# Spreading 36 DRAM casts over four tiles of layer 0 instead of two, in a recurrent decoder step with a fixed instruction order

**Profile.** How to read it: one execution, slowest core, us unless ns; L and a number is a source line. 1 busy time by engine, 2 the same in 40 slices (tenths; PEclk the granted TensorE clock), 3 DMA queues, 4 the chain that set the end, 5 groups by cost and what they waited for, 6 DMA issues and landing times.

```text
span 2537.7 us, 51345 instructions; the slowest of 8 cores (2516.1 to 2537.7 us)
## 1 busy us (share of the span) xinstructions
PE 2300.4 (91%) x14844; PEld 1232.1 (49%) x14844; DVE 1815.6 (72%) x3323; ACT 1634.1 (64%) x2923; POOL 807.8 (32%) x1010
## 2 busy tenths in 40 slices
...
GB/s 199 158 175 155 110 175 207 207 184 199 212 174 168 199 194 238 220 288 225 143 215 262 228 209 225 218 183 150 133 158 184 150 134 161 179 258 282 306 233 242
DMA packets 123423, 503.79 MB, mean 199 GB/s; under 512 B 13824, under 2 KB 14352, under 8 KB 113936
## 3 DMA queue, kind: packets, MB, share of 16 engines
q1 hardware_dynamic: 101808, 420.04, 51.0%
q0 software_dynamic: 21344, 80.48, 21.4%
...
## 4 chain that ended last, share of the span: by engine, by line
PE 65%; DVE 14%; DMA 8%; issue 6%; ACT 4%; POOL 2%; DVEq 0%; ACTq 0%; POOLq 0%; SPq 0%
PE bank L1204 64%; DVE xc L1975 3%; DMA wf_s<-wbf 3%; DVE xc L1972 2%; DMA wm_s<-wbf 2%; DVE h L1967 1%; DVE Sx L1975 1%; ACT L1549 1%; DVE h L1975 1%; DVE MT L1967 1%; DMA hbx_s<-hin 1%; DMA hbx_s<-hsp 1%; DMA wm_s<-wts 1%; DVEq L720 0%; POOL Y L2388 0%
## 5 line engine op out<-in xcount | busy, mean ns | idle before, releaser
L1204 PE MATMUL bank<-hbx_s,wm_s 128*128 128x512 bf16 (+1 forms) x3040 | 625.5, 355 | 33.8 <-DMA wm_s<-wts 16.4
L1204 PE MATMUL bank<-hbm_s,wf_s 128*128 128x512 bf16 (+1 forms) x2560 | 512.8, 354 | 27.3 <-DMA wf_s<-wbf 7.7
L1204 PE MATMUL bank<-hid_s,wf_s 128*128 128x512 bf16 (+1 forms) x2560 | 498.1, 350 | 13.7 <-DMA wf_s<-wbf 11.7
L1204 PEld LDWEIGHTS bank<-hbx_s,wm_s 128*128 128x128 bf16 x3040 | 279.1, 100 | 312.1 <-issue 57.0
L1549 ACT ACT_TABLE_LOAD x276 | 354.1, 1283 | 98.7 <-PE bank L1204 65.9
L1204 PEld LDWEIGHTS bank<-hbm_s,wf_s 128*128 128x128 bf16 x2560 | 233.6, 100 | 260.2 <-issue 44.3
L1204 PEld LDWEIGHTS bank<-hid_s,wf_s 128*128 128x128 bf16 x2560 | 232.5, 98 | 250.2 <-issue 20.4
L1551 ACT ACTIVATE rl<-bank 128x512 f32<-128x512 f32 (+1 forms) x320 | 167.6, 532 | 145.8 <-PE bank L1204 134.8
L1204 PE MATMUL bank<-yT_s,wm_s 128*128 128x512 bf16 (+1 forms) x1280 | 250.5, 355 | 10.3 <-POOL yT_s L2388 4.9
L1967 DVE TENSOR_TENSOR hid_s<-bank,rl 128x512 bf16<-128x512 f32 (+1 forms) x256 | 148.2, 591 | 107.6 <-ACT rl L1551 103.2
L1975 DVE SCALAR_TENSOR_TENSOR xc<-u,pcol_s,xc 128x512 f32<-128x512 f32 (+2 forms) x288 | 186.0, 646 | 31.1 <-DVE xc L1975 0.5
...
## 6 DMA issues: line engine op xcount, KB each, us to landing
wm_s<-wbf SPq DMA_DIRECT2D x284, 512.0 KB, 6.6
wf_s<-wbf SPq DMA_DIRECT2D x256, 512.0 KB, 6.0
wf_s<-wts POOLq DMA_DIRECT2D x64, 512.0 KB, 9.3
wbf<-wf_s SPq DMA_DIRECT2D x64, 512.0 KB, 9.1
wbf<-wts POOLq DMA_DIRECT2D x36, 512.0 KB, 11.0
wm_s<-wts POOLq DMA_DIRECT2D x26, 512.0 KB, 12.0
wbf<-wm_s SPq DMA_DIRECT2D x26, 512.0 KB, 9.9
...
```

The lines of the kernel that those rows point to most:

```text
L1204: return e.matmul(out, lhsT=lhsT, rhs=rhs, start=start, stop=stop)
```

**Starting point.**

| what | value |
|---|---|
| time, median of 3 runs | 2547.84 us (2542.55 to 2554.14) |
| the profiled execution's own time | 2539.22 us |
| its span (slowest core; all cores 2516.1 to 2537.7) | 2537.7 us |
| TensorE matmul busy | 2300.4 us, 91% |
| VectorE / ScalarE / GpSimd busy | 1815.6 / 1634.1 / 807.8 us |
| GpSimd's DMA queue (q0), share of the 16 DMA engines | 21.4%, 80.48 MB |
| sync's DMA queue (q1), the same | 51.0%, 420.04 MB |
| chain that ended last | TensorE 65%, VectorE 14%, DMA 8%, issue 6%, ScalarE 4% |

**Computes.**

```python
for layer in range(2):
    if layer % 2 == 0:    # layer 0: Mamba-2 SSD heads and RG-LRU blocks side by side
        mixed, states = _even_mixer(h, ...)
    else:                 # layer 1: GLA heads and HGRN2 heads side by side
        mixed, states = _odd_mixer(h, ...)
    h = _layer_norm(ALPHA * h + mixed, ln1_g, ln1_b)
    h = _layer_norm(ALPHA * h + square(relu(h @ w1)) @ w2, ln2_g, ln2_b)
# h: 16 meta tokens + 2048 prompt tokens of a sequence, and 8 tokens each of 16 sample sequences, 1024 channels
# each mixer: one input projection, a chunked recurrence, one output projection; the states are outputs too
```

**Modification.** No instruction is added or taken away. The list of GpSimd places the 36 casts anew. Counted by the first item of each tile's mixer (`cv.0`), the casts stood 1, 15, 20 and 0 in the stretches of the second, third, fourth and fifth tile; they stand 11, 4, 16 and 5 there after. The lists of TensorE, ScalarE, VectorE and the sync queue, the rest of GpSimd's and the bank string are all new as well: neighbouring items change places nearly everywhere, also in tiles that have no cast.

```diff
     "pool": """
...
-cv.2.h lsm.7 cv.2.t1 cv.3.t1 cv.3.h cv.4.t1 cv.4.h cv.5.t1 cv.5.h cv.6.t1 cv.6.h cv.7.t1 cv.7.h cv.8.t1 df.4 s3.0.a df.5 s3.0.z cv.8.h s3.1.a cv.9.t1
...
-df.23 rg2.3.y1 df.24 lsm.1 lsm.3 wc.0 cv.0 cv.1.h wc.1 lsm.5 df.25 wc.2 df.26 lsm.7 ts.0.b cv.1.t1 cv.2.t1 cv.2.h df.27 cv.3.h cv.3.t1 df.28 cv.4.h
-df.29 lsf.1 cv.4.t1 cv.5.t1 cv.5.h df.30 cv.6.h cv.6.t1 lsf.3 df.31 wc.3 wc.4 cv.7.h lsf.5 s3.0.a lsf.7 cv.7.t1 cv.8.t1 cv.8.h cv.9.t1 s3.1.a s3.0.z
...
-rg2.2.y1 rg1.3.m0 wc.34 lsf.3 wc.35 rg2.2.y0 rg2.3.y1 lsf.5 rg2.3.y0 lsf.7 sx.0 cv.0 sx.1 cv.1.h lsm.1 ts.0.b lsm.3 cv.1.t1 cv.2.t1 cv.2.h cv.3.t1
...
+rg1.3.x1 rg2.1.y1 rg1.2.m1 rg2.1.y0 cv.1.h rg1.3.m1 rg1.3.m0 rg2.2.y1 ts.0.b rg2.2.y0 rg2.3.y1 rg2.3.y0 dm.23 dm.24 dm.25 wc.0 lsm.1 lsm.3 lsm.5 lsm.7
+wc.1 cv.1.t1 cv.2.t1 cv.2.h cv.3.h cv.3.t1 cv.4.t1 cv.4.h cv.5.t1 cv.5.h cv.6.t1 cv.6.h cv.7.t1 wc.2 cv.7.h cv.8.t1 df.4 wc.3 s3.0.a s3.0.z df.5
+cv.8.h s3.1.a cv.9.t1 s3.1.z cv.9.h df.6 df.7 df.8 s3.2.a cv.10.t1 s3.2.z s3.3.a s3.3.z wc.4 cv.10.h cv.11.t1 df.9 cv.11.h cv.12.t1 wc.5 df.10 df.11
+s3.4.a s3.4.z cv.12.h cv.13.t1 s3.5.a df.12 s3.5.z wc.6 df.13 cv.13.h df.14 cv.14.t1 wc.7 s3.6.a s3.6.z rg1.0.x0 s3.7.a cv.14.h s3.7.z cv.15.t1 df.15
...
+lsf.3 wc.30 rg2.2.y0 rg2.3.y1 lsf.5 rg2.3.y0 sx.0 lsf.7 sx.1 cv.0 cv.1.h ts.0.b lsm.1 lsm.3 cv.1.t1 cv.2.t1 cv.2.h lsm.5 cv.3.h cv.3.t1 cv.4.t1 bm.0
+sv.0 cv.4.h cv.5.h cv.5.t1 sx.2 wc.31 sv.1 cv.6.h cv.6.t1 cv.7.t1 lsm.7 cv.7.h cv.8.t1 wc.32 s3.0.a s3.0.z sx.3 cv.8.h sx.4 s3.1.a s3.1.z sv.2 cv.9.h
+s3.2.a cv.9.t1 s3.2.z cv.10.t1 sx.5 cv.10.h s3.3.a s3.3.z cv.11.h wc.33 cv.11.t1 bm.1 sv.3 s3.4.a sx.6 cv.12.t1 sv.4 cv.12.h s3.4.z s3.5.a sx.7
+cv.13.h s3.5.z cv.13.t1 wc.34 s3.6.a s3.6.z cv.14.h sv.5 rg1.0.x0 cv.14.t1 s3.7.a s3.7.z rg1.0.x1 cv.15.h sv.6 wc.35 rg1.0.m0 rg1.0.m1 cv.15.t1
```

More of the change, by code:

```diff
@@ L215 @@
[L215 to L222, removed]
@@ new lines @@
+s1.2.g1 cv.6 s2.3.e s1.3.g1 s2.0.u s3.0.y s1.1.x s3.0.i s2.1.u z.2 s3.1.y s1.3.g0 s3.1.i cv.7 s1.4.g0 s1.2.x s1.4.g1 s2.4.e z.3 s2.2.u s1.3.x s3.2.y
+cv.8 s2.3.u s3.2.i s2.5.e s1.5.g0 cv.9 s1.5.g1 s3.3.y z.4 s3.3.i z.5 s1.6.g0 s2.6.e s1.4.x s1.6.g1 s2.4.u cv.10 gn.0 s3.4.y s1.7.g0 cv.11 s3.4.i
+s1.5.x s1.7.g1 cv.12 s2.5.u s3.5.y z.6 cv.13 s3.5.i s1.6.x rg1.0.g0 s2.7.e z.7 rg1.0.g1 s2.6.u s3.6.y rg1.1.g0 cv.14 s3.6.i s1.7.x s2.7.u s3.7.y
+rg1.1.g1 cv.15 rg1.0.r0 rg1.0.i0 s3.7.i cv.16 cv.17 gn.1 rg1.0.i1 rg1.0.r1 rg1.1.r0 rg1.1.i0 rg1.1.i1 rg1.1.r1 cv.18 cv.19 rg1.2.g1 rg1.3.g1 rg1.2.g0
@@ new lines @@
+rg1.2.i0 rg1.2.r0 rg1.2.i1 rg1.2.r1 rg1.3.g0 rg1.3.i0 rg1.3.r0 rg1.3.i1 rg1.3.r1 dt.0 op.0 op.1 op.2 op.3 op.4 op.5 op.6 op.7 lsm.1.x s2.0.e lsm.3.x
+lsm.0 cv.0 lsm.5.x cv.1 s2.1.e dt2.0.t s1.0.g1 lsm.1.s lsm.2 s1.0.g0 lsm.7.x lsm.3.s cv.2 lsm.4 lsm.5.s cv.3 lsm.6 cv.4 cv.5 lsm.7.s dt2.0.e cv.6
+s1.1.g1 z.0 cv.7 bt.0 bt.1 cb.0 z.1 cb.1 s1.1.g0 s1.2.g0 p1.0 p1.1 s2.2.e s1.0.x s1.2.g1 p1.2 s2.0.u s3.0.y s1.1.x p1.3 s3.0.i z.2 s1.3.g0 s2.1.u
+s3.1.y s1.3.g1 s2.3.e p1.4 s3.1.i s1.4.g0 cv.8 p1.5 s1.2.x z.3 p1.6 p1.7 s2.4.e s2.2.u s3.2.y s1.3.x p1.8 s3.2.i p1.9 cv.9 s2.3.u s1.4.g1 s3.3.y
@@ new lines @@
+dt.0 p1.20 p1.21 p1.22 p1.23 op.0 op.1 op.2 op.3 op.4 op.5 p1.24 p1.25 lsm.0 lsm.1.s op.6 lsm.2 lsm.1.x lsm.3.s lsm.3.x s2.0.e op.7 lsm.4 p1.26
+lsm.5.s dt2.0.t lsm.5.x p1.27 p1.28 p1.29 s2.1.e cv.0 p1.30 dt2.0.e lsm.6 cv.1 s1.0.g1 s1.0.g0 lsm.7.s lsm.7.x p1.31 cv.2 bt.0 cv.3 p2.8 p2.9 p2.10
+cv.4 s1.1.g1 p2.11 s1.1.g0 bt.1 cv.5 cb.0 lsf.1.x lsf.0 p2.12 s1.0.x p2.13 lsf.1.s p2.14 s2.0.u s3.0.y s1.1.x lsf.3.x s1.2.g0 lsf.2 s1.2.g1 s3.0.i
+lsf.3.s lsf.5.x cv.6 cb.1 s2.2.e lsf.4 s1.3.g0 cv.7 p2.15 s3.1.y s2.1.u s1.3.g1 cv.8 lsf.5.s lsf.6 s2.3.e z.0 lsf.7.x lsf.7.s s3.1.i p1.0 p1.1 s1.2.x
@@ new lines @@
+z.0 bt.1 lsm.2 lsm.5.x lsm.3.s lsm.4 cb.0 s3.0.i cv.5 lsm.5.s lsm.6 z.1 lsm.7.s sv.2.e cb.1 cv.6 s1.1.g1 lsm.7.x cv.7 s1.0.x s1.1.g0 s1.2.g1 s1.2.g0
+s2.2.e z.2 s1.1.x s2.0.u sv.0.a sv.0.b sv.0.c sv.0.d s2.3.e z.3 s2.1.u s3.0.y sv.1.a sv.1.b sv.1.c sv.1.d s3.1.i s3.1.y p1.0 s3.2.i s1.3.g1 sv.3.e
+s2.4.e p1.1 s1.2.x p1.2 p1.3 s1.3.x s2.2.u sv.2.a sv.2.b sv.2.c s1.3.g0 sv.2.d s2.3.u s3.2.y cv.8 cv.9 s3.3.i s1.4.g0 p1.4 p1.5 s1.4.g1 p1.6 p1.7
+s3.3.y s1.5.g0 s1.5.g1 s1.4.x p1.8 p1.9 gn.0 s1.6.g1 s3.4.y p1.10 s2.5.e sv.3.a sv.3.b sv.4.e cv.10 p1.11 s2.4.u sv.3.c z.4 s2.6.e sv.3.d s1.5.x
@@ new lines @@
+c0b.8.v0 c5.6 c3.7 c2.8.k c2.8.s c0a.10.k p1.16 p1.17 c0b.8.g0 c3.8 p2.6 p2.7 p1.18 p1.19 c4.7 c0b.9.v0 c2.9.k c0a.10.q c5.7 c2.9.s c0a.11.k p1.20
+p1.21 c3.9 p1.22 p1.23 c0b.9.g0 p1.24 p1.25 p1.26 p1.27 c2.10.k c4.8 c0b.10.v0 p1.28 p1.29 c5.8 p1.30 p1.31 c0b.10.g0 c2.10.s c0a.11.q c4.9 c3.10
+c2.11.k c0b.11.g0 c5.9 c0b.11.v0 c4.10 c2.11.s p2.8 p2.9 c5.10 c3.11 c4.11 lsf.0 lsf.1.s lsf.1.x c5.11 p2.10 p2.11 op.0 op.1 lr.0 op.2 c0a.0.gk
+c0a.1.gk p2.12 p2.13 lsf.2 op.3 lsf.3.s lsf.4 lsf.3.x lsf.5.x lsm.0 p2.14 lsf.5.s op.4 lsf.6 lsm.1.x lsm.3.x p2.15 lsm.1.s c0a.2.gk lsm.2 op.5 lsf.7.x
@@ new lines @@
+c2.4.k c4.3.o0 c4.3.o c0b.4.g0 c0b.5.v0 c3.4 p2.3 c5.3 p2.4 c0a.6.k c0a.4.q c0a.5.q c0a.6.q p2.5 c2.4.s c0b.5.g0 c2.5.k c2.5.s c4.4 p2.6 c3.5 c5.4
+p1.16 p1.17 c0a.7.k p2.7 c2.6.s c0b.6.v0 c4.5 c2.6.k p1.18 c5.5 p1.19 c0a.8.k p1.20 p1.21 p1.22 c0b.6.g0 c3.6 p1.23 c0a.7.q c2.7.k p1.24 p1.25
+c0b.7.v0 c0a.8.q p1.26 p1.27 c4.6 c0b.7.g0 p1.28 c5.6 p1.29 c0b.8.v0 p1.30 p1.31 c0a.9.q c0b.8.g0 c2.8.k c0a.9.k c3.7 c2.7.s c0a.10.q c3.8 c2.8.s
+c0a.10.k c4.7 p2.8 c5.7 c0b.9.v0 c0b.10.v0 c0b.9.g0 c2.9.k c2.9.s c4.8 c0a.11.q c3.9 c5.8 c0a.11.k p2.9 c0b.11.v0 c4.9 p2.10 c2.10.k c2.10.s p2.11
@@ new lines @@
+lsm.7.x lsm.4 lsm.5.s c0a.3.gk c0b.0.v0 c0a.1.q lsm.6 lsm.7.s c0b.0.v1 c2.0.k c2.0.s c0b.1.v1 c0a.1.k c0b.1.v0 c0a.2.q c3.0.u0 c3.0.u c0b.0.g0
+c0b.0.g1 c0a.2.k p1.0 c4.0.o0 p1.1 p1.2 c4.0.o c2.1.s p1.3 c5.0 c0b.2.v1 p1.4 p1.5 p1.6 c0a.3.q p1.7 p1.8 p1.9 p1.10 c2.1.k p1.11 c2.2.s p1.12 p1.13
+p1.14 c0b.1.g0 c3.1.u0 c3.1.u p1.15 c2.2.k c0b.1.g1 c0a.3.k c4.1.o0 c4.1.o c0b.2.v0 c5.1 p2.0 c3.2.u0 c3.2.u c0b.2.g0 c0b.2.g1 c0a.4.k c4.2.o0 c4.2.o
+c2.3.s c0b.3.v1 c2.3.k c5.2 c0b.3.v0 c0b.3.g0 c0a.4.q c3.3.u0 c3.3.u c0b.3.g1 c0a.5.k c4.3.o0 c0b.4.g0 c4.3.o c0b.4.v0 p2.1 c2.4.k c0a.5.q c5.3
@@ new lines @@
+s1.1.d0 ld.0 z.1 dt2.0.e sl.5 cv.6 s2.0.b s2.1.b0 s1.2.d0 s1.2.d1 s2.1.b s2.2.eb z.2 gn.0.q0 s2.2.b0 sl.6 cv.7 s2.3.eb s1.3.d1 gn.0.q1 z.3 sl.7
+s1.3.d0 s2.2.b s1.4.d0 s1.4.d1 cv.8 s2.3.b0 s2.4.eb s2.3.b cv.9 gn.0.q2 z.4 s2.4.b0 sl.8 s1.5.d1 s1.5.d0 z.5 s2.5.eb gn.0.q cv.10 gn.0.x s2.4.b sl.9
+cv.11 s1.6.d0 s2.5.b0 s1.6.d1 s2.6.eb gn.1.q0 sl.10 cv.12 s2.5.b z.6 s2.6.b0 s1.7.d0 s1.7.d1 s2.7.eb gn.1.q1 cv.13 sl.11 s2.6.b z.7 s2.7.b0 rg1.0.e0
+rg1.0.e1 rg1.1.e0 gn.1.q2 cv.14 s2.7.b rg1.0.r0 rg1.0.i0 rg1.0.q0 gn.1.q rg1.1.e1 gn.1.x cv.15 rg1.0.r1 rg1.0.i1 cv.16 rg1.0.l0 rg1.0.q1 cv.17
@@ new lines @@
+rg1.0.w0 rg1.1.r1 rg1.1.i1 rg1.1.r0 rg1.1.i0 rg1.1.q0 rg1.0.l1 rg1.1.q1 rg1.0.w cv.18 cv.19 rg1.1.l0 rg1.1.w0 rg1.1.l1 rg1.1.w rg1.2.i0 rg1.2.e1
+rg1.2.r0 rg1.2.i1 rg1.2.r1 rg1.2.q0 rg1.2.q1 rg1.2.l0 rg1.2.w0 rg1.3.i1 rg1.3.e1 rg1.3.r1 rg1.3.r0 rg1.3.i0 rg1.2.l1 rg1.3.q1 rg1.2.w rg1.3.q0
+rg1.2.e0 rg1.3.l1 rg1.3.l0 rg1.3.w rg1.3.w0 rg1.3.e0 s2.0.b0 dt.0.d dt.0.te lsm.0 lsm.1 s2.0.eb lsm.2 cv.0 cv.1 s2.1.eb dt2.0.t lsm.3 lsm.4 s1.0.d1
+lsm.5 s1.0.d0 lnAm.0.t lsm.6 lsm.7 cv.2 sl.0 cv.3 sl.1 dt2.0.e lnAm.0.e cv.4 sl.2 lnBm.0 lnBm.1 cv.5 lnBm.2 sl.3 z.0 cb.0 lnBm.3 lnBm.4 lnBm.5 lnBm.6
@@ new lines @@
+s2.6.b cv.13 z.7 rg1.0.e1 s2.7.b0 s2.7.b gn.1.q2 rg1.1.e0 cv.14 rg1.0.r0 rg1.0.i0 rg1.0.q0 cv.15 gn.1.q rg1.0.i1 cv.16 rg1.1.r0 rg1.0.r1 cv.17
+rg1.0.l0 rg1.0.q1 rg1.0.w0 rg1.1.i1 rg1.1.r1 rg1.0.l1 gn.1.x rg1.0.w rg1.1.q0 rg1.1.q1 rg1.1.e1 rg1.1.i0 cv.18 cv.19 rg1.2.r1 rg1.2.i1 rg1.2.r0
+rg1.1.l1 rg1.2.q1 rg1.1.w rg1.1.l0 rg1.2.q0 rg1.1.w0 rg1.2.i0 rg1.2.e0 rg1.2.l0 rg1.2.l1 rg1.2.w0 p1.16 rg1.3.r0 rg1.3.i0 p1.17.r rg1.2.e1 rg1.3.q0
+rg1.3.e0 rg1.3.e1 rg1.3.r1 rg1.3.i1 p1.18 rg1.3.q1 rg1.2.w p1.17.s p1.19.r p1.19.s rg1.3.l1 rg1.3.w rg1.3.l0 rg1.3.w0 dt.0.d p1.20 p1.21.r p1.21.s
@@ new lines @@
+p1.22 s2.0.b0 dt.0.te p1.23.r lsm.0 p1.23.s lsm.1 p1.24 p1.25.r lsm.2 p1.25.s lsm.3 lsm.4 lsm.5 s2.0.eb lsm.6 p1.26 dt2.0.t p1.27.r p1.27.s p1.28
+p1.29.r s2.1.eb p1.29.s lsm.7 cv.0 p1.30 dt2.0.e cv.1 sl.0 s1.0.d1 s1.0.d0 p1.31.r lnAm.0.t sl.1 p1.31.s bt.0 cv.2 cv.3 sl.2 lsf.0 lnAm.0.e lsf.1 sl.3
+cv.4 bt.1 sl.4 lnBm.0 lnBm.1 cb.0 cv.5 lsf.2 lnBm.2 s1.1.d1 s1.1.d0 lnBm.3 lnBm.4 sl.5 lsf.3 s2.0.b lsf.4 s2.1.b0 s1.2.d0 lsf.5 cv.6 cb.1 s2.2.eb
+s1.2.d1 cv.7 lsf.6 lnBm.5 lnBm.6 lnBm.7 sl.6 cv.8 lsf.7 s2.1.b z.0 lnAf.0.t s2.2.b0 s1.3.d1 s1.3.d0 p1.0 s2.3.eb p1.1.r p1.1.s gn.0.q0 p1.2 sl.7
@@ new lines @@
+p1.3.r p1.3.s cv.9 s1.4.d1 p1.4 s2.2.b s2.3.b0 p1.5.r p1.5.s z.1 lnAf.0.e p1.6 s2.3.b p1.7.r gn.0.q1 p1.7.s p1.8 sl.8 p1.9.r lnBf.0 p1.9.s p1.10
+lnBf.1 p1.11.r p1.12 p1.11.s s2.4.b0 lnBf.2 lnBf.3 p1.13.r p1.14 p1.13.s lnBf.4 p1.15.r s2.4.eb p1.15.s z.2 s1.5.d1 lnBf.5 lnBf.6 s1.4.d0 sl.9 s2.4.b
```

(34 more changed lines are left out.)

624 lines of the change are left out of this document (274 added, 350 removed), and 30 rows, old and new, of the table BANKS.

**After the run.** Run time went up by 1.7%.

The kernel after took 2583.5 us in its profiled execution. Compared with the kernel before in interleaved runs the ratio is 1.0168, 95% interval 1.014 to 1.0196, which is about 43 us on 2544.8 us. Executions in which one die runs at a visibly lower clock are left out of every ratio here. The prediction had 2549 us with a range up to 2570 us.

A forecast was written before the change was run, and what follows sets the result against it. TensorE was taken to set the pace where casts leave, its exchange with VectorE to bound the second tile. Terms of -3, +1 and +3 us sum to +1, with unsigned 10 us for new orders: 2549 us, range 2528 to 2570.

The forecast's parts named there:

- the relief of the third and fourth tile: Third and fourth tiles, where casts leave: TensorE is nearly full, so relieving the DMA engines wins about 3 us at most.
- The price of the casts in the second tile: Second tile: ten more casts, about 40 us of DMA, fit into 61 us free; counted as +1 us.
- The price of the casts in the fifth tile: Fifth tile: five casts, 20 us of DMA beside a share of 0.81; loss of 2 to 5 us, counted as +3.
- the last term of the sum: New orders elsewhere in the kernel: they move waits either way, by an estimated 10 us with no sign from the rows.
- The way to the other side: Second and fifth tile: new orders return half of 21 and 18 idle us, giving 2528 us; faster by over 0.5%: 0.20.

**Why the prediction was wrong.**

The main cause of the 43 us is the new order of the engines' items and banks, not the casts. With the new lists and the casts put back in the third and fourth tile the kernel was slower by 1.62%, with the casts spread by 1.68%. The new lists in the fifth tile alone cost 0.81%, in layer 1 alone, where no cast runs, 0.80%. Orders and banks were always changed together, so their shares are not told apart.

- That the relief of the third and fourth tile is worth almost nothing held. With the casts alone moved both tiles together took 508.5 us, beside 508.2 before. With the whole change the DMA share fell from 0.91 to 0.75 at 448 to 560 us, and they took 512.0 us. TensorE had been 99% busy in those windows before.
- The price of the casts in the second tile was given as 1 us, since their DMA time fits into what is free. With the casts alone moved, under the lists of before, it was 12 us. TensorE waited 3.8 us for f32 weights, 2.5 for activations and 1.8 for bf16 weights there, and by the medians the tile's last stretch had 6.8 us at half clock in place of none. The step that failed is to price the casts by a sum over the DMA engines. The sum itself was near: their share over the 196 us rose from 0.69 to 0.86. Yet the stretch from 400 to 440 us had nothing left: its share went from 0.93 and 0.90 to 1.00 and 1.03. A mean over a tile hid the place that counts.
- The price of the casts in the fifth tile, given as 3 us, was about 5 us under the lists of before. Under the new lists neither price appeared: with the casts spread or put back, the second tile ended 7.8 us late and the kernel 42.8 or 44.0 us late. In the second tile TensorE waits there for GpSimd's last products in both (5.6 and 6.8 us ahead of the output projection), which may hide the casts; no run tested that.
- The step that decided was the last term of the sum, the new orders elsewhere, sized at an estimated 10 us of either sign. With the casts left where they were, the new orders cost 1.62%, about 41 us. By the trace of the whole change, on cores 0 to 3, 25.1 us of the loss are idle TensorE and 19.9 us its lower clock. That term was set from no row, though it covered nearly all of the diff. What could have warned is in the trace of the kernel before: in the 210.4 us of the fifth tile TensorE was idle for 29.8 us and at half clock for 39.3, and in the 254.0 us of the tenth for 29.3 and 30.7, and these two lost 14.3 and 10.6 us. It is no sure sign: the stretch up to the second tile's first projection, idle for 84.6 us, lost only 4.0.
- The way to the other side, that the orders return half of the idle time of the second and fifth tile, did not happen: the fifth tile's idle time rose from 29.8 to 38.6 us.

How an order makes a wait is shown in one place. GpSimd built a mask of 4.0 us ahead of a state's decay; ScalarE's read of the next decay waited 4.2 us for that, it held a PSUM bank, and the MLP's matmul, which needs neither, waited 3.7 us for the bank. With this one item put back the wait went, and the fifth tile took 220.6 us in place of 224.7; the kernel's ratio moved only from 1.0168 to 1.0159, within the intervals. That a late GpSimd item stops everything behind it fits the Trainium skill (TensorE: Matmul & The Clock Gate, section Architectural detail: the array is 16× 32×32, not 1× 128×128), which calls GpSimd's queue "per-Q7 strict FIFO", served in the order of issue; the trace agrees, as the decay starts at 1086.13 us, right when the mask ends. For the other waits of the new lists, such as those for ScalarE in the tenth tile, the traces give the waits but no run took one away. Their shares stay open.
